# Weights stored as one contiguous run per partition and slice

## The diff under test

The host lays out w_in, w_out, w_up, w_down, pool_w and the small projection wba so that what one partition takes of one slice lies in one contiguous run (16 KB of float32 for a slice of w_in, w_up or a half of w_out, 11 KB for one of w_down). A slice is loaded by one transfer, so the two transfers of a w_in slice and of a w_up slice become one; TensorE waits on that one. The buffer of w_out is split into halves, and the addresses of its matmuls follow. The matmuls, their order, the bytes, the casts and the waits on buffers are as before. The host's own work is not part of the time.

```diff
@@ -330,9 +330,10 @@
         self.st_conv = din("st_conv", [48, 3072]); self.st_rec = din("st_rec", [16, 8, 128, 128])
         self.st_pool = din("st_pool", [240, D]); self.st_ffn = din("st_ffn", [2, 32, 5632])
         self.meta = din("meta", [NMETA, D])
-        self.w_in = din("w_in", [D, 4112]); self.wba = din("wba", [D, 16])
-        self.w_out = din("w_out", [D, D]); self.pool_w = din("pool_w", [4, 256, 256])
-        self.w_up = din("w_up", [2, D, 5632]); self.w_down = din("w_down", [2, DFF, D])
+
+        self.w_in = din("w_in", [8, 128, 4096]); self.wba = din("wba", [128, 128])
+        self.w_out = din("w_out", [2, 128, 4096]); self.pool_w = din("pool_w", [128, 2048])
+        self.w_up = din("w_up", [2, 11, 128, 4096]); self.w_down = din("w_down", [2, 8, 128, DFF])
         self.vecs_d = din("vecs", [128, NV]); self.consts_d = din("consts", [128, NCONST]); self.masks_d = din("masks", [128, 1024])
         self.scr = nc.dram_tensor("scr", [len(SUPER), 56, 2, 128], F32, kind="Internal").ap()
         self.yp = dout("yp", [SEQ, D]); self.ys = dout("ys", [128, D])
@@ -447,7 +448,7 @@
                 b["oT"] = A([128, 1024], F32)
         if stage == "O":
             self.aoff = self.wo_at
-            b["wo"] = A([128, 8, D], BF16)
+            b["wo"] = A([128, 2, 8, 512], BF16)
         if stage == "F":
             b["xn"] = A([128, 8, 2 + NT], BF16)
             b["hT"] = A([128, 22, NT], BF16)
@@ -729,7 +730,7 @@
         for ti, tile in enumerate(tiles):
             self.pool_norm(pool, k, "P", b, ti, tile)
         self.pool_halo(pool, k, "P", b["xn"])
-        pool.e.dma_start(out=b["wba"], in_=self.wba.rearrange("(kc p) f -> p kc f", p=128)).then_inc(*S["wba"].mark(k))
+        pool.e.dma_start(out=b["wba"].rearrange("p a f -> p (a f)"), in_=self.wba).then_inc(*S["wba"].mark(k))
 
         def load(u):
             if u >= 3:
@@ -737,8 +738,7 @@
                 if st.last:
                     pool.wait_ge(S["so"], k, "P", u - 3)
             ld = S["ldw%d" % (u % 3)]
-            pool.e.dma_start(out=b["w"][u % 3][:, :, 0:384], in_=self.w_in[:, u * 384:(u + 1) * 384].rearrange("(kc p) f -> p kc f", p=128)).then_inc(*ld.mark(k, "P", u, 0))
-            pool.e.dma_start(out=b["w"][u % 3][:, :, 384:512], in_=self.w_in[:, 3072 + u * 128:3072 + (u + 1) * 128].rearrange("(kc p) f -> p kc f", p=128)).then_inc(*ld.mark(k, "P", u, 1))
+            pool.e.dma_start(out=b["w"][u % 3].rearrange("p a f -> p (a f)"), in_=self.w_in[u]).then_inc(*ld.mark(k, "P", u))
         for u in range(3):
             load(u)
         if st.last:
@@ -781,7 +781,7 @@
             t, w = tiles[ti], b["w"][u % 3]
             pe.wait_ge(S["xn"], k, "P", ti)
             if j == 0 and ti == 0:
-                pe.wait_ge(S["ldw%d" % (u % 3)], k, "P", u, 1)
+                pe.wait_ge(S["ldw%d" % (u % 3)], k, "P", u)
             if j < 3:
                 pb = self.ring.take(pe, (k, "P", fc, ti), S["cv"], k, "P", fc, ti, "end")
                 out, rhs = pb[:, 0:t.n + 3], xn[:, :, t.c0:t.c0 + t.n + 3]
@@ -1301,7 +1301,7 @@
     def pool_out(self, pool, k, st):
         S, wo = self.S, self.B[k]["O"]["wo"]
         for half in range(2):
-            pool.e.dma_start(out=wo[:, :, half * 512:(half + 1) * 512], in_=self.w_out[:, half * 512:(half + 1) * 512].rearrange("(kc p) f -> p kc f", p=128)).then_inc(*S["ldw%d" % half].mark(k, "O"))
+            pool.e.dma_start(out=wo[:, half].rearrange("p a f -> p (a f)"), in_=self.w_out[half]).then_inc(*S["ldw%d" % half].mark(k, "O"))
 
     def pe_out(self, pe, k, st):
         S, b = self.S, self.B[k]["O"]
@@ -1314,7 +1314,7 @@
                     pe.wait_ge(S["ldw1"], k, "O")
                 pb = self.ring.take(pe, (k, "O", ti, dc), S["x"], k, "O", ti, dc)
                 for kc in range(8):
-                    i = pe.e.matmul(pb[:, 0:t.n], lhsT=b["wo"][:, kc, dc * 128:(dc + 1) * 128], rhs=ONT[:, kc, t.c0:t.c0 + t.n], start=(kc == 0), stop=(kc == 7))
+                    i = pe.e.matmul(pb[:, 0:t.n], lhsT=b["wo"][:, dc // 4, kc, dc % 4 * 128:dc % 4 * 128 + 128], rhs=ONT[:, kc, t.c0:t.c0 + t.n], start=(kc == 0), stop=(kc == 7))
                 i.then_inc(*S["dn"].mark(k, "O", ti, dc))
 
     def dve_out(self, dve, k, st):
@@ -1353,14 +1353,12 @@
                 if st.last:
                     pool.wait_ge(S["so"], k, sg, u - 3)
             ld = S["ldw%d" % (u % 3)]
-            for ab in range(2):
-                o = ab * DFF + u * 256
-                pool.e.dma_start(out=b["w"][u % 3][:, ab], in_=self.w_up[l][:, o:o + 256].rearrange("(kc p) f -> p kc f", p=128)).then_inc(*ld.mark(k, sg, u, ab))
+            pool.e.dma_start(out=b["w"][u % 3].rearrange("p a c f -> p (a c f)"), in_=self.w_up[l, u]).then_inc(*ld.mark(k, sg, u))
 
         def load_down(dc):
             if dc >= 3:
                 pool.wait_ge(S["dn"], k, sg, nt - 1, dc - 3)
-            pool.e.dma_start(out=b["wd"][dc % 3], in_=self.w_down[l][:, dc * 128:(dc + 1) * 128].rearrange("(i p) d -> p i d", p=128)).then_inc(*S["ldd%d" % (dc % 3)].mark(k, sg, dc))
+            pool.e.dma_start(out=b["wd"][dc % 3].rearrange("p i d -> p (i d)"), in_=self.w_down[l, dc]).then_inc(*S["ldd%d" % (dc % 3)].mark(k, sg, dc))
         load_up(0); load_up(1)
         if st.last:
             self.pool_state_edge(pool, k, sg, b, "fcw%d" % l, NFC)
@@ -1396,7 +1394,7 @@
         for i in range(22):
             u = i // 2
             w = b["w"][u % 3]
-            pe.wait_ge(S["ldw%d" % (u % 3)], k, sg, u, 1)
+            pe.wait_ge(S["ldw%d" % (u % 3)], k, sg, u)
             for ti, t in enumerate(tiles):
                 pe.wait_ge(S["xn"], k, sg, ti)
                 for ab in range(2):
@@ -1508,7 +1506,7 @@
     def pool_pool(self, pool, k, st):
         S, b = self.S, self.B[k]["M"]
         self.enter(pool, k, st, "M")
-        pool.e.dma_start(out=b["pw"], in_=self.pool_w.rearrange("g (ci p) e -> p g ci e", p=128)).then_inc(*S["ldw0"].mark(k, "M"))
+        pool.e.dma_start(out=b["pw"].rearrange("p g c e -> p (g c e)"), in_=self.pool_w).then_inc(*S["ldw0"].mark(k, "M"))
         for ti, tile in enumerate(st.tiles()):
             self.pool_norm(pool, k, "M", b, ti, tile)
         last = len(st.tiles()) - 1
@@ -1953,11 +1951,17 @@
     nc = _get_nc()
     vecs = build_vecs(inp)
     consts = build_consts()
-    w_in = f(inp["gdn_w_in"][0])
-    wba = f(w_in[:, 4096:4112])
+    w_in = np.asarray(inp["gdn_w_in"][0]).reshape(8, 128, 4112).transpose(1, 0, 2)
+    qkv, z = w_in[:, :, :3072].reshape(128, 8, 8, 384), w_in[:, :, 3072:4096].reshape(128, 8, 8, 128)
+    w_up = np.asarray(inp["ffn_w_up"]).reshape(2, 8, 128, 2, 11, 256)
+    w_down = np.asarray(inp["ffn_w_down"]).reshape(2, 22, 128, 8, 128)
     shared = {
-        "meta": f(inp["meta_tokens"]), "w_in": w_in, "wba": wba, "w_out": f(inp["gdn_w_out"][0]),
-        "pool_w": f(inp["pool_w"][0]), "w_up": f(inp["ffn_w_up"]), "w_down": f(inp["ffn_w_down"]),
+        "meta": f(inp["meta_tokens"]), "w_in": f(np.concatenate([qkv, z], 3).transpose(2, 0, 1, 3)).reshape(8, 128, 4096),
+        "wba": f(w_in[:, :, 4096:]).reshape(128, 128),
+        "w_out": f(np.asarray(inp["gdn_w_out"][0]).reshape(8, 128, 2, 512).transpose(2, 1, 0, 3)).reshape(2, 128, 4096),
+        "pool_w": f(np.asarray(inp["pool_w"][0]).reshape(4, 2, 128, 256).transpose(2, 0, 1, 3)).reshape(128, 2048),
+        "w_up": f(w_up.transpose(0, 4, 2, 3, 1, 5)).reshape(2, 11, 128, 4096),
+        "w_down": f(w_down.transpose(0, 3, 2, 1, 4)).reshape(2, 8, 128, DFF),
         "vecs": vecs, "consts": consts, "masks": build_masks(),
     }
     in_maps = []
```

## The computation

```python
def trunk(x, ...):
    for i in range(DEPTH):                       # DEPTH = 2, D_MODEL = 1024, D_FF = 2816
        h = rmsnorm(x, norm_mix[i])
        if i % N_MIXERS == 0:
            m, c, S = gdn_mixer(h, ...)          # layer 0: h @ w_in (1024 x 4112), conv, chunked delta rule, o @ w_out
        else:
            m, pbuf = pool_mixer(h, ...)         # layer 1: window means, four 256 x 256 maps (pool_w)
        x = x + m
        h = rmsnorm(x, norm_ffn[i])
        f, fbuf = conv_ffn(h, ...)
        x = x + f
    return rmsnorm(x, norm_final)

def conv_ffn(h, prev, w_up, conv_w, conv_b, w_down):
    u = jnp.einsum('bld,df->blf', h, w_up)       # 1024 x 5632
    uc, buf = causal_dwconv(prev, u, conv_w)
    a, b = uc[..., :D_FF], uc[..., D_FF:]
    return jnp.einsum('blf,fd->bld', jax.nn.silu(a) * b, w_down), buf    # 2816 x 1024
```

## Where the time went without the edit

| what | before |
|---|---|
| median time of 3 runs | 2646.11 us (2643.96 to 2648.0) |
| the profiled execution, its time and its span | 2643.85 us, 2642.3 us (core 6) |
| spans of the eight cores | 2618.2 to 2642.3 us |
| mean granted clock of TensorE on core 6 | 0.836 |
| busy: TensorE, VectorE, ScalarE, GpSimd | 73%, 58%, 40%, 40% of the span |
| chain that ended last: TensorE, DMA, GpSimd, VectorE | 63%, 9%, 8%, 8% of the span |
| transfers issued by GpSimd (queue q0) | 352400 packets, 141.41 MB, 46.6% of the 16 DMA engines' span |

### Profiler output for the unedited kernel

How to read it: one execution, slowest core, us unless ns; L and a number is a source line. 1 busy time by engine, 2 the same in 40 slices (tenths; PEclk the granted TensorE clock), 3 DMA queues, 4 the chain that set the end, 5 groups by cost and what they waited for, 6 DMA issues and landing times.

```text
span 2642.3 us, 43419 instructions; the slowest of 8 cores (2618.2 to 2642.3 us)
## 1 busy us (share of the span) xinstructions
PE 1920.2 (73%) x14445; PEld 1272.0 (48%) x14445; DVE 1533.2 (58%) x2998; ACT 1066.8 (40%) x2044; POOL 1068.7 (40%) x1047
## 2 busy tenths in 40 slices
PE   4966779639948667699729976957521699918996
PEld 3655546426634456455415544546420366504664
DVE  3856568258428667477258625956612388147852
ACT  3635456017225456365106513646500166014631
POOL 3344145265325254245274514443333344274431
PEclk8968889859978888899859987978855699957998
DMA  6720278738928320288627856621086666906783
GB/s 105 81 67 17 33 96 107 70 48 109 108 88 104 58 61 6 39 106 96 65 28 101 93 68 129 81 75 33 13 108 175 106 83 79 105 1 94 89 97 72
DMA packets 429809, 204.42 MB, mean 77 GB/s; under 512 B 186402, under 2 KB 424114, under 8 KB 429361
## 3 DMA queue, kind: packets, MB, share of 16 engines
q0 software_dynamic: 352400, 141.41, 46.6%
q1 hardware_dynamic: 77192, 60.23, 7.9%
HBM read 321.83 MB, written 21.18 MB: 130 GB/s over the span
## 4 chain that ended last, share of the span: by engine, by line
PE 63%; DMA 9%; POOL 8%; DVE 8%; issue 6%; ACT 5%; SPq 0%; DVEq 0%; ACTq 0%; POOLq 0%
PE pb L1406 25%; PE pb L1421 11%; PE pb L792 8%; POOL arena L1538 3%; PE pb L986 3%; DMA o_srec<-arena 3%; PE pb L1317 3%; POOL arena L689 2%; PE pb L712 2%; PE pb L971 2%; PE pb L1413 2%; DMA arena<-w_up 1%; ACT arena L1079 1%; DVE arena L1168 1%; DVE arena L719 1%
## 5 line engine op out<-in xcount | busy, mean ns | idle before, releaser
L1779 DVE SCALAR_TENSOR_TENSOR arena<-pb,vecs_sb,arena 128x384 f32<-128x384 f32 (+1 forms) x1488 | 764.8, 568 | 168.2 <-ACT arena L1450 124.3
L1406 PE MATMUL pb<-arena 128*128 128x386 bf16 (+1 forms) x4224 | 674.6, 322 | 23.8 <-DMA arena<-w_up 23.8
L1406 PEld LDWEIGHTS pb<-arena 128*128 128x128 bf16 x4224 | 412.3, 98 | 283.0 <-issue 39.7
L1450 ACT ACTIVATE arena<-pb,vecs_sb 128x384 f32<-128x384 f32 (+1 forms) x528 | 345.0, 655 | 253.0 <-PE pb L1406 242.7
L1377 POOL TENSOR_TENSOR arena<-arena 128x384 bf16<-128x384 f32 (+1 forms) x264 | 255.5, 968 | 382.7 <-ACT arena L1442 265.7
L1421 PE MATMUL pb<-arena 128*128 128x384 bf16 (+1 forms) x2112 | 328.3, 318 | 3.4 <-DMA arena<-w_down 3.4
L697 ACT ACTIVATE arena<-xT 128x384 bf16<-128x384 f32 (+1 forms) x120 | 50.7, 493 | 605.5 <-DVE xT L1488 321.9
L1079 ACT ACTIVATE arena<-pb 128x512 bf16<-128x512 f32 (+1 forms) x463 | 232.9, 608 | 141.6 <-PE pb L1040 48.0
L792 PE MATMUL pb<-arena 128*128 128x387 bf16 (+3 forms) x1536 | 254.2, 329 | 25.9 <-DMA arena<-w_in 25.6
L1421 PEld LDWEIGHTS pb<-arena 128*128 128x128 bf16 x2112 | 206.3, 98 | 124.4 <-issue 4.8
L792 PEld LDWEIGHTS pb<-arena 128*128 128x128 bf16 x1536 | 152.2, 100 | 126.0 <-issue 37.2
(11 more groups left out here) (192 smaller groups left out, 2311.4 us busy)
## 6 DMA issues: line engine op xcount, KB each, us to landing
arena<-w_up POOLq DMA_DIRECT2D x132, 512.0 KB, 8.2
arena<-w_down POOLq DMA_DIRECT2D x48, 704.0 KB, 8.9
arena<-w_in POOLq DMA_DIRECT2D x24, 768.0 KB, 9.7
arena<-scr SPq DMA_DIRECT2D x34, 512.0 KB, 5.6
arena<-st_rec SPq DMA_DIRECT2D x16, 512.0 KB, 4.6
o_srec<-arena SPq DMA_DIRECT2D x16, 512.0 KB, 5.5
arena<-xp SPq DMA_DIRECT2D x14, 512.0 KB
yp<-arena SPq DMA_DIRECT2D x14, 512.0 KB, 2.7
```

Of the source, the lines that this page charges most:

```text
L1406: ins = pe.e.matmul(pb[:, 0:t.n + 2], lhsT=w[:, ab, kc, (i % 2) * 128:(i % 2 + 1) * 128], rhs=b["xn"][:, kc, t.c0:t.c0 + t.n + 2], start=( ...
L1450: act.e.activation(out=b["t0"][c % 6][:, 0:t.n], in_=R.of(k, sg, "up", idx, ab)[:, 2:2 + t.n], func=AF.Identity, bias=self.vcol(fcb, fc), ...
L1779: i = dve.e.scalar_tensor_tensor(out=out[:, off:off + m], in0=pb[:, off + tap:off + tap + m], scalar=w, in1=out[:, off:off + m], op0=ALU.m ...
```

## Timing with the edit

New time over old: 0.9944, so faster.

The changed kernel takes 2631.23 us (median of 4 runs, 2629.06 to 2633.54) against 2647.06 us: a ratio of 0.9944, 95% interval 0.9931 to 0.9958, so 15.8 us or 0.6% less. Runs in which one die of the chip stood at a lower clock are left out of all ratios and means here. The mean span of a core falls by 13.5 us, from 2634.1 to 2620.6 us (means over 8 cores of 10 and 4 runs; the 10 are of a later series of the kernel before). The slowest core gains a little more than the mean, because the cores lie closer together: it lay 12.7 us above the mean of its run before and 8.9 after.

What follows compares the result with a forecast made beforehand. TensorE was taken to bound the kernel, with weights on the path only at stage starts. Gains of 8 or 9, about 4, 1, and 1 or 2 us made 14 at best, taken as 11: 2635 us, range 2620 to 2645.

Steps and rivals of the forecast that it cites:

- only the starts of stages count: Weights delay TensorE only at stage starts; at most some 63 us, 2.4%, can be had; steady slices and GpSimd's time give nothing.
- The issue saved by one transfer: At each start of w_up, one transfer in place of two takes away one issue, 0.88 us.
- First pass, 8 or 9 us: Gain at the first pass's three stage starts, where all cores load together at only 120 to 180 GB/s: 8 or 9 us.
- 2.5 to 3 us on each of three starts: First pass, each stage start: contiguous reads may help while all cores load together, 2.5 to 3 us each.
- Second pass, about 4 us: Gain in the second pass, from the saved issue and faster movement by longer runs, 1.3 us a start: about 4 us.
- a rate that rises from 198 to 215 GB/s: Where a core has memory to itself, longer runs take a 1 MB slice from 5.3 to about 4.9 us.
- the other side: Slower case: 8 long pieces per DMA engine and slice cost 2 us more at eight starts, about 2662 us; chance 0.08.
- w_out about 1, w_down 1 or 2: Gains of 1 us for w_out and 1 or 2 us for w_down, whose runs are the shortest.
- 14 at best: Sum of the gains put on first pass, second pass, w_out and w_down: 14 us at best.
- the step from 14 to 11: The sum of 14 us at best was taken as 11, since TensorE's stages are otherwise unchanged.

## Afterwards

### Why the prediction was right

**The main cause.** TensorE waits less for the first weights of a stage, because they now come in runs of 11 to 16 KB (wba, a small projection queued ahead of w_in: 512 B) and not of 64 B to 2 KB. In the two profiled executions these waits, and the last ones on w_down, fall by 12.3 us in the mean of the cores, and the mean span falls by 11.2 us (13.5 in the mean of all runs). Nearly half of it is one wait: that for the first slice of w_in in the first pass, 12.4 us before and 6.5 after. That the length of the runs does it, and neither their place nor the number of transfers, is shown by three runs: with each slice in one block of HBM but the old short runs the time was that of before (ratio 1.0002), with the long runs of w_in and w_up scattered 128 and 352 KB apart it was 0.9915 of before, and with two transfers a slice in place of one 0.9940, where the change itself gave 0.9944.

**That only the starts of stages count: right, as far as the traces show.** The forecast said that the weights stand on the path only there (and w_down a little), and that steady slices and GpSimd's spare time give nothing. GpSimd is busy 156 us less, and yet the matmuls inside a stage take what they took (80.1 us in the first projection, both times). The chain that ended last holds as much of GpSimd as before, 8%. With the new layout for the first three slices of w_in and w_up alone, the mean span fell by 6.4 of the 13.5 us. What was missing stood in part in waits again: against the changed kernel 3.5 us for w_in behind the old wba, 1.8 in the down projections of the first pass, 1.0 at w_out. Where the rest went is not shown.

**The issue saved by one transfer (0.88 us a start): wrong.** With two transfers again the gain stayed. The cores stand in pairs (0 and 1, 2 and 3, and so on), and one of a pair reaches a stage some us ahead of the other. On the four cores ahead, at the first feed-forward (F0) of the second pass, the first slice of w_up landed 8.7 us after the first issue in two transfers of short runs, 8.6 us in one transfer of long runs, and 7.8 us in two halves of long runs. So the issue that was saved was lost again on the way. It is not the single transfer as such: with the long runs scattered, one transfer took 7.4 to 7.6 us. Why the packed one is slower is open.

**First pass, 8 or 9 us: right in sum, wrong in its parts.** I had put 2.5 to 3 us on each of three starts. Measured were 5.9 for the projection and 1.1 and 0.8 for the two feed-forwards, so that the sum fits is luck. What I did not see was wba, 1024 runs of 64 B in the queue ahead of w_in. With wba alone put back into short runs, the first slice of w_in landed after 12.4 us and not 9.8, and TensorE's waits at the starts of stages grew by 5.7 us; the time (0.9952 of before) cannot be told from that of the change (0.9944). With wba alone in the new layout the time was that of before (ratio 1.0005); w_in itself was then still in short runs. At the three projection starts long runs in wba alone, or in all but wba, gained some 2 us, and both together 8.

The Trainium skill, on its page "DMA: Bandwidth & Descriptors" under "Specifications", asks for at least 512 B a transfer for line rate and names a read-modify-write below that. The traces agree as far as the direction goes: wba, which lands in runs of 32 B before and 256 B after, takes 4.8 us from issue to landing in the first pass before and 2.7 after (means of eight cores). That a read-modify-write is at work no run here shows.

**Second pass, about 4 us: wrong.** It came to nothing: -1.0 at the projection, +0.7 and +0.6 at the two feed-forwards. The sum was 0.88 us a start for the issue, which did not come, and 0.4 us for a rate that rises from 198 to 215 GB/s. The rate did rise to 214 GB/s on a core that runs ahead of its neighbour; but the 215 had been read from w_out, where it was the sum of two queues and w_out alone came at 144, so that it fits is luck. What the sum left out is the neighbour. Before the change the cores of a pair lay 15 to 17 us apart at F0, and all eight had their first slice after 8.4 to 8.9 us. In the changed kernel they lie 6 to 11 us apart; the four cores ahead have it after 8.5 to 8.7 us, and the four behind, whose neighbour is still loading, after 9.4 to 10.6. This is read from the traces; no run set the lag. The mechanism that I had named for the other side, long pieces that start or finish later, does not explain the loss: in the kernel with wba alone put back, whose transfers of w_up are the same and whose cores lie 11 to 16 us apart, the slice landed after 8.8 and 8.7 us, as before the change (8.7).

**w_out about 1, w_down 1 or 2: right.** They gave 0.7 and 2.0. The third pass gave another 2.2 us at its P and F starts, which the forecast put at nothing without a reason. The terms of the forecast add up to 14 to 16 us, not to 14 at best, and the step from 14 to 11 had no row behind it. That 2635 us was forecast and 2631 measured is thus in part luck: the 4 us of the second pass did not come, the third pass and the slowest core, which came closer to the mean of the cores (12.7 us above it before, 8.9 after), made up for them and more.

**Left open.** The same w_in transfer landed after 15.6 us in the first pass and after 9.9 in the second, before the change. In the first pass the two cores of a pair issue it within 3 us of each other, in the second 11 to 16 us apart. That fits the slowing by the neighbour, but no run took the cores apart.

### What to carry to other kernels

Look for the transfers that an engine waits for at the start of a stage, and give those long contiguous runs first; the bulk of a load that is hidden gained nothing here. Count what is queued ahead of them too: 1024 runs of 64 B were enough to delay the megabyte behind them by 2.6 us. Fewer transfers and a tidy block in memory were worth nothing here; a wait whose length differs from core to core (7 to 18 us) is the sign to look for. Then see which core starts how far behind which: a change that takes out waits also shifts the cores against each other. And before you read a rate from a line, see whose bytes it counts.

### What the runs showed of the hardware that I had not expected

- Long runs that lie 128 KB (w_in) or 352 KB (w_up) apart were no worse than the same runs packed in a block, and rather better: ratio 0.9915 (0.9891 to 0.9938) against 0.9944 (0.9931 to 0.9958), with the starts of w_up in the second pass landing after 8.6 and 8.5 us and not 9.3 and 9.2 (on the cores ahead of their neighbour, F0: 7.4 and not 8.6). The Trainium skill, on "DMA: Bandwidth & Descriptors" under "Latency and other measured facts", reports slow copies, issued on the sync and scalar queues, at row pitches of 2 MiB and more and advises padding or contiguous tiles. No run here reached such a pitch, and at 128 and 352 KB the contiguous tile was not the faster one.
- Where the loads of GpSimd's queue and SyncE's stores ran side by side, the DMA engines moved as many packets of the one as of the other: 717 and 712 from 2063 to 2068 us before, 140 and 140 from 2052 to 2057 us after. So the longer packets took the larger share, 204 GB/s for w_out and not 144, and the store beside it took 14.3 us to land and not 12.9.
- GpSimd's time to issue a transfer hardly depends on its bytes, and less than in proportion on its runs: 1342 ns for 2816 runs (w_down before), 910 for 1024 (w_up before, 512 KB; 939 for wba, 32 KB), 528 to 592 for 128 (after).
